# The near inverse of a chunked scan as a running sum with block-diagonal weights, and narrow spreads with 128-column weights

## The diff under test

The near inverse is computed as Q = I + A, Y1 = A2 Q + Q, Y2 = A2 Y1 + Q, W8 = A2 Y2 + Q. A2 is kept as a block-diagonal 128x128 weight for the two heads on the partitions, with zeros set once by GpSimd, so that one matmul of 128 rows does what two of 64 rows did. A2 itself is made without crossing the halves for the second direction. A2T, A4 and Q1 and the raised A2 are no longer made. VectorE adds Q when it keeps Y1, Y2 and W8; ScalarE keeps A2 in two halves of 64 partitions. In the spreads of the steps whose result has 64 columns, a weight of 64 rows and 128 columns stands in place of two weights of 64 columns.

```diff
-            def heads(b, width, lhs, rhs):
+            def heads(b, width, lhs, rhs, crossed=True):
 
                 out = over_banks(b, width)
                 for j in range(NJ):
                     for hp in (LOW, HIGH):
                         mm(out[hp, 0, j], lhs[hp, 0, j], rhs[hp, 0, j], start=True, stop=True)
-                    for hp, to in ((LOW, HIGH), (HIGH, LOW)):
+                    for hp, to in ((LOW, HIGH), (HIGH, LOW)) if crossed else ((LOW, LOW), (HIGH, HIGH)):
                         last = mm(out[to, 1, j], lhs[hp, 1, j], rhs[hp, 1, j], start=True, stop=True)
                 return last
...
+            def blocks_product(name, b, blocks, rhs, width=C):
+
+                out = over_banks(b, width)
+                for j in range(NJ):
+                    for d in range(2):
+                        last = mm(out[:, d, j], blocks[:, d, j].rearrange("p a c -> p (a c)"), rhs[:, d, j],
+                                  start=True, stop=True)
+                last.then_inc(turns_of(name), 1)
...
-                product("A2", prep_bank(s, 0), B1, B2)
-                product("A2T", prep_bank(s, 1), B2, B1)
-
-            def fourths_of_near(s):
-                waits(s, "A2_kept", "A2T_kept")
-                product("A4", prep_bank(s, 0), B4, B3)
-
-            def part_of_near(s):
-                waits(s, "A4_kept", "Q0_kept")
-                product("Q1", prep_bank(s, 0), B4, Q)
+                product("A2", prep_bank(s, 0), B1, B2, crossed=False)
+
+            def two_of_near(s):
+                waits(s, "A2_kept", "Q0_kept")
+                blocks_product("Y1", prep_bank(s, 0), A2, Q)
+
+            def three_of_near(s):
+                waits(s, "Y1_kept")
+                blocks_product("Y2", prep_bank(s, 0), A2, B3)
...
             def inverse_of_near(s):
-                waits(s, "Q1_kept", "A2_raised")
-                product("W8", prep_bank(s, 0), A2I, B3)
+                waits(s, "Y2_kept")
+                blocks_product("W8", prep_bank(s, 0), A2, B3)
...
-                for to, k0, k1, g0, g1 in spread_parts(s):
-                    for hp, rows in ((0, LOW), (1, HIGH)):
-                        last = mm(spread_out(s, d, j)[hp][to], KX[s % 2][rows, d, j, k0:k1],
-                                  RX[s % 2][rows, d, j, columns_after(s)], start=start, stop=False)
+                for hp, rows in ((0, LOW), (1, HIGH)):
+                    last = mm(spread_out(s, d, j)[hp], KX[s % 2][rows, d, j, C:3 * C],
+                              RX[s % 2][rows, d, j, columns_after(s)], start=start, stop=False)
                 return last
...
-                for to, k0, k1, g0, g1 in spread_parts(s):
-                    for hp, rows in ((0, LOW), (1, HIGH)) if d == 0 else ((1, LOW), (0, HIGH)):
-                        last = mm(spread_out(s, d, j)[hp][to],
-                                  GR[rows, j, 2 * d + g0:2 * d + g1, :].rearrange("p a c -> p (a c)"),
-                                  XB[rows, d, j, columns(s)], start=False, stop=stop)
+                for hp, rows in ((0, LOW), (1, HIGH)) if d == 0 else ((1, LOW), (0, HIGH)):
+                    last = mm(spread_out(s, d, j)[hp], GR[rows, j, 2 * d:2 * d + 2, :].rearrange("p a c -> p (a c)"),
+                              XB[rows, d, j, columns(s)], start=False, stop=stop)
                 return last
...
+            def keep_blocks(s, name, dst):
+                act.wait_ge(*turn(name, s))
+                made = over_banks(prep_bank(s, 0), C)
+                A(dst[LOW, :, :, 0, :], made[LOW], ACT.Copy)
+                keep(s, name + "_kept", dst[HIGH, :, :, 1, :], made[HIGH])
...
+            def keep_sum(s, name, dst):
+                dve.wait_ge(*turn(name, s))
+                if name == "Y1":
+                    dve.wait_ge(*turn("Q0_kept", s))
+                tt(dst, over_banks(prep_bank(s, 0), C), Q, ALU.add).then_inc(turns_of(name + "_kept"), 1)
...
-                if i >= 1:
-                    dve.wait_ge(*turn("M2T_raised", i - 1))
-                keep(i, "A2T", B4)
                 if i >= 1:
                     keep_factor(i - 1)
-                keep_raised(i, "A4", 0, B4)
+                keep_sum(i, "Y1", B3)
+                if 1 <= i < STEPS - 1:
+                    stage_reads(i + 1)
+                keep_sum(i, "Y2", B3)
                 if i >= READ_FROM:
                     keep_keys(i)
-                if 1 <= i < STEPS - 1:
-                    stage_reads(i + 1)
                 if i >= 1:
                     keep_spread(i - 1, 0)
-                dve.wait_ge(*turn("Q0_kept", i))
+                keep_sum(i, "W8", W8)
                 keep(i, "MT", B1)
...
-                pool.wait_ge(*turn("far_kept", i))
-                raise_one(i, "A2_raised", A2I, B3, "A2_kept")
```

More of the change, by code:

```diff
@@ L302, in two_blocks @@
         cond_rows = m1.take(D)
-        m1.take(D)
+        A2 = m1.take(2, NJ, 2, C)
         at_h = Places(mem, arena, total)
@@ L341, in two_blocks @@
         EI = ms.take(*pair)
-        B1, B2, B3, B4, Q, A2I = (ms.take(*pair) for _ in range(6))
-        AO = A2I
+        B1, B2, B3, B4, Q, AO = (ms.take(*pair) for _ in range(6))
         WR = ms.take(*triples)
@@ L573, in two_blocks @@
         READ_FROM = 4
-        JOBS = {"prep_made": (("removalsT", "removals", "A2", "A2T", "A4", "Q1", "W8", "M", "MT", "M2", "M2T", "turned",
+        JOBS = {"prep_made": (("removalsT", "removals", "A2", "Y1", "Y2", "W8", "M", "MT", "M2", "M2T", "turned",
                                "M4T"),
-                              ("removalsT", "removals", "A2", "A2T", "A4", "Q1", "keys_turned", "W8", "M", "MT", "M2",
+                              ("removalsT", "removals", "A2", "Y1", "Y2", "keys_turned", "W8", "M", "MT", "M2",
                                "M2T", "X0", "turned", "M4T")),
-                "prep_kept_by_scalar": (("removalsT_copied", "keys_kept", "A2_kept", "Q1_kept", "W8_kept", "M_kept",
+                "prep_kept_by_scalar": (("removalsT_copied", "keys_kept", "A2_kept", "M_kept",
                                          "X0_kept", "M2_kept", "reads_kept"),
-                                        ("removalsT_copied", "A2_kept", "Q1_kept", "keys_kept", "W8_kept", "M_kept",
+                                        ("removalsT_copied", "A2_kept", "keys_kept", "M_kept",
                                          "M2_kept", "X0_kept", "reads_kept")),
-                "prep_kept_by_vector": (("AT_kept", "A_kept", "A2T_kept", "A4_kept", "MT_kept", "M2T_kept", "M4T_kept",
+                "prep_kept_by_vector": (("AT_kept", "A_kept", "Y1_kept", "Y2_kept", "W8_kept", "MT_kept", "M2T_kept", "M4T_kept",
                                          "gram_kept"),
-                                        ("AT_kept", "A_kept", "A2T_kept", "A4_kept", "GU_kept", "MT_kept", "M2T_kept",
+                                        ("AT_kept", "A_kept", "Y1_kept", "Y2_kept", "GU_kept", "W8_kept", "MT_kept", "M2T_kept",
                                          "M4T_kept", "gram_kept")),
-                "prep_kept_by_pool": (("Q0_kept", "far_kept", "A2_raised", "MT_raised", "M2T_raised"),) * 2,
+                "prep_kept_by_pool": (("Q0_kept", "far_kept", "MT_raised", "M2T_raised"),) * 2,
                 "chain_made": (("X1", "X2", "X3", "spread0", "spread1", "state_made"),) * 2,
@@ L977, in heads, with product @@
                         mm(out[hp, 0, j], lhs[hp, 0, j], rhs[hp, 0, j], start=True, stop=True)
-                    for hp, to in ((LOW, HIGH), (HIGH, LOW)):
+                    for hp, to in ((LOW, HIGH), (HIGH, LOW)) if crossed else ((LOW, LOW), (HIGH, HIGH)):
                         last = mm(out[to, 1, j], lhs[hp, 1, j], rhs[hp, 1, j], start=True, stop=True)
                 return last
-            def product(name, b, lhs, rhs, width=C):
-                heads(b, width, lhs, rhs).then_inc(turns_of(name), 1)
+            def product(name, b, lhs, rhs, width=C, crossed=True):
+                heads(b, width, lhs, rhs, crossed).then_inc(turns_of(name), 1)
+            def blocks_product(name, b, blocks, rhs, width=C):
[5 more added lines that the diff above has]
+                last.then_inc(turns_of(name), 1)
             def removals(s):
@@ L1006, in other_removals, with square_of_near @@
                 product("removals", prep_bank(s, 1), reads[:, :, :, FIRST], keys)
-            def squares_of_near(s):
+            def square_of_near(s):
                 waits(s, "A_kept", "AT_kept")
@@ L1081, in third_factor @@
                 solve(s, "X3", MTI, X0)
-            def spread_parts(s):
-                return ((slice(0, P), C, 3 * C, 0, 2),) if width_of(s) == 2 * C else ((LOW, C, 2 * C, 0, 1), (HIGH, 2 * C, 3 * C, 1, 2))
             def spread_out(s, d, j):
@@ L1181, in beside_projection @@
                 if j >= 14:
-                    (removals, squares_of_near, fourths_of_near, part_of_near, inverse_of_near)[j - 14](0)
```

(26 more changed lines are left out.)

## The computation

```python
def rwkv_scan(prep, state0, readout):
    r, kd, v, kk, a, decay, _ = prep
    xs = (shared_dirs(r), per_dir(kd), shared_dirs(v), shared_dirs(kk), per_dir(a), per_dir(decay))

    def step(s, inp):
        r_t, k_t, v_t, kk_t, a_t, w_t = inp
        sa = jnp.einsum("dbhij,dbhj->dbhi", s, kk_t)
        s = (s * w_t[..., None, :] - sa[..., :, None] * (kk_t * a_t)[..., None, :]
             + v_t[..., :, None] * k_t[..., None, :])
        y = jnp.einsum("dbhij,dbhj->dbhi", s, r_t) if readout else None
        return s, y

    return lax.scan(step, state0, xs)
...
    state_c, y_c = rwkv_scan(prep_c, state0, ctx_out)
    _, y_l = rwkv_scan(prep_l, state_c, True)
```

## The kernel as it stood

| what | before |
|---|---|
| time, median of 3 | 1212.7 us |
| the profiled execution: time, span | 1212.71 us, 1210.9 us |
| granted TensorE clock, mean | 0.997 |
| TensorE matmuls busy | 1147.8 us (95%), 10221 instructions |
| VectorE, ScalarE, GpSimd busy | 545.6, 357.5, 128.1 us |
| products of the scan (`heads`): first and last start | 135.3 and 322.5 us |
| a ScalarE copy of 128x512 from PSUM in the scan | 597 ns |
| the same of 64x512 | 598 ns |
| a VectorE copy of 128x512 from PSUM in the scan | 689 ns |

### One profiled run, no edit

How to read it: one execution, slowest core, us unless ns; L and a number is a source line. 1 busy time by engine, 2 the same in 40 slices (tenths; PEclk the granted TensorE clock), 3 DMA queues, 4 the chain that set the end, 5 groups by cost and what they waited for, 6 DMA issues and landing times.

```text
span 1210.9 us, 23528 instructions
## 1 busy us (share of the span) xinstructions
PE 1147.8 (95%) x10221; PEld 781.9 (65%) x10221; DVE 545.6 (45%) x1105; ACT 357.5 (30%) x821; POOL 128.1 (11%) x177
## 2 busy tenths in 40 slices
PE   5999987788899999999999999999999989999997
PEld 3444866677788888888886687667687633333322
DVE  4499434445647999991232801663162130000001
ACT  4336244454413221101102712444420032111102
POOL 0002544444001001120000000000000010000000
PEclk9999999999999999999999999999999999999999
DMA  9981000000366444333542333111345469999993
GB/s 394 407 326 60 2 21 22 13 12 22 108 243 278 147 164 162 136 141 124 186 159 107 132 139 139 70 70 70 147 181 194 176 240 416 422 422 421 421 421 135
DMA packets 28262, 225.50 MB, mean 186 GB/s; under 512 B 3520, under 2 KB 5696, under 8 KB 7808
## 3 DMA queue, kind: packets, MB, share of 16 engines
q1 hardware_dynamic: 27616, 222.17, 47.1%
q0 software_dynamic: 400, 1.52, 0.4%
q10 hardware_dynamic: 144, 0.31, 0.1%
HBM read 220.84 MB, written 1.05 MB: 183 GB/s over the span
## 4 chain that ended last, share of the span: by engine, by line
PE 86%; DVE 7%; issue 3%; ACT 2%; POOL 1%; DMA 1%; SPq 0%; DVEq 0%; ACTq 0%
PE ps L845 25%; PE ps L1605 9%; PE ps L1395 7%; PE ps L1340 6%; PE ps L1441 5%; PE ps L1653 5%; PE ps L977 5%; PE ps L1408 3%; PE ps L1615 2%; PE ps L1493 2%; PE ps L979 2%; PE ps L877 1%; PE ps L1582 1%; DVE mem L2230 1%; PE ps L1356 1%
## 5 line engine op out<-in xcount | busy, mean ns | idle before, releaser
L845 PE MATMUL ps<-mem 128*128 128x256 f32 (+2 forms) x1424 | 350.3, 404 | 1.6 <-DVE mem L2641 1.0
L845 PEld LDWEIGHTS ps<-mem 128*128 128x128 f32 x1424 | 266.3, 189 | 82.3 <-issue 35.7
L2503 DVE SCALAR_TENSOR_TENSOR mem<-ps,mem 128x189 f32<-128x189 f32 (+2 forms) x352 | 148.2, 431 | 12.2 <-ACT mem L1937 1.4
L977 PE MATMUL ps<-mem 64*64 64x64 f32 (+1 forms) x2176 | 96.7, 234 | 18.0 <-issue 5.0
L1605 PE MATMUL ps<-mem 128*34 128x512 f32 x512 | 112.6, 593 | 0.0
L979 PE MATMUL ps<-mem 64*64 64x64 f32 (+1 forms) x2176 | 96.9, 234 | 6.4 <-issue 6.3
L977 PEld LDWEIGHTS ps<-mem 64*64 64x64 f32 x2176 | 82.7, 134 | 29.6 <-issue 9.2
L1717 ACT ACTIVATE mem<-ps 128x512 f32<-128x512 f32 (+4 forms) x110 | 68.5, 640 | 95.1 <-PE ps L979 69.7
L979 PEld LDWEIGHTS ps<-mem 64*64 64x64 f32 x2176 | 82.7, 134 | 10.6 <-issue 10.5
L1395 PE MATMUL ps<-mem 128*128 128x272 f32 x368 | 85.3, 392 | 0.0
L1605 PEld LDWEIGHTS ps<-mem 128*34 128x34 f32 x512 | 29.7, 112 | 79.9 <-issue 79.8
(11 more groups left out here) (323 smaller groups left out, 1339.5 us busy)
## 6 DMA issues: line engine op xcount, KB each, us to landing
mem<-experts SPq DMA_DIRECT2D x96, 1024.0 KB, 14.4
mem<-weights SPq DMA_DIRECT2D x42, 2048.0 KB, 8.0
mem<-late_ada SPq DMA_DIRECT2D x16, 1024.0 KB, 6.8
mem<-weights SPq DMA_DIRECT2D x3, 1536.0 KB, 6.8
mem<-weights SPq DMA_DIRECT2D x8, 512.0 KB, 3.9
mem<-tokens SPq DMA_DIRECT2D x1, 2048.0 KB, 7.9
mem<-mem SPq DMA_DIRECT2D x32, 64.0 KB, 2.1
mem<-consts SPq DMA_DIRECT2D x1, 1519.0 KB, 17.8
```

Source lines behind the costliest of these rows:

```text
L845: last = mm(bank(j % banks)[:, 0:nn], w[:, kc, c * P:(c + 1) * P], rr(kc), start=kc == 0, stop=kc == KD - 1)
L977: mm(out[hp, 0, j], lhs[hp, 0, j], rhs[hp, 0, j], start=True, stop=True)
L2503: n(stt(out=o, in0=src[:, r0 + dy:r1 + dy, c0 + dx:c1 + dx], scalar=prm("ffn_conv", tap * 2 * NG + j), in1=o, op0=ALU.mult, op1=ALU.add))
```

## Timing with the edit

Slower: a run takes 1.8% more time than it did.

The changed kernel takes 1235.3 us (median of 4 runs, 1233.6 to 1236.4) against 1212.7 us: a ratio of 1.0177, 95% interval 1.0157 to 1.0197, or 22.6 us slower. Its profiled execution took 1236.4 us, with a span of 1234.6 us against 1210.9, so the traces show 23.7 us.

A forecast was written before the change was run, and what follows sets the result against it. TensorE was taken to bound the scan. The terms 30 + 8 + 5 - 16 gave +27 us, less a little for fewer instructions, +25: 1238 us, range 1217 to 1257.

The forecast's parts named there:

- 107 ns a matmul: Near inverse: a weight of 128 columns has this floor, so three products take 1.71 us each, 1.24 us more.
- TensorE gets 30 us from the products and 8 from the spreads, 38 in all: Scan: three products cost 3.7 us more a step, 30 us in 8 steps; narrow spreads up to 8 us more.
- Longer products fill waits worth 16 us, against 5 of new ones: TensorE's scan queue: filled waits of about 2 us a step save 16 us; VectorE's order and ScalarE's halved copy cost 5.
- The step ahead of it: Scan: TensorE is busy 10.44 and 9.95 us in two 13 us stretches, so 2.6 to 3.1 us of a step are waits.
- VectorE keeps W8 behind the spread's copy in late steps: VectorE's queue in late steps: with the halved copy of A2 costing ScalarE a second 0.6 us, some 5 us.
- The narrow spreads add up to 8 us, and fewer instructions give back a little: Five steps, four groups each: 0.46 us grows to 0.86, up to 8 us; fewer instructions take +27 to +25.
- the pace of 58 ns for four matmuls: Near inverse before: groups of four 64x64 matmuls follow every 58 ns, so a 64-column product takes 0.47 us.
- The other side: Block weights load at 58 ns, products cost 0.9 us, all hides, halved instructions end some issue waits: 1207 us; faster 0.14.

The follow-up runs named there:

- W8 kept first: The changed kernel with VectorE keeping W8 ahead of the copy of the forward spread in steps 5 to 7: 1231.1 us, ratio 1.0148.
- the run meant to separate them: The kernel before with the narrow spreads' 128-column weights alone, plus a two-column matmul beside each narrow one to restore the instruction count: 1231.8 us, ratio 1.0146.

## Review

### Why the prediction was right, and where a term was off

The time forecast was 1238 us in 1217 to 1257, slower at 0.81; measured 1235.3. The main cause is the one it named: **three products of each step use weights of 128 columns, and such a weight takes 107 ns, which 64 moving columns don't fill.** With the same sum done by 64x64 quarters of the same blocks, the kernel took 1215.4 us, as the kernel before did beside it (1214.6); with 128 moving columns in place of 64 it stayed at 1235.4. By the ratios (1.0177 and 1.0008) the width of the weight is worth some 20 of the 22.6 us.

- *107 ns a matmul, read from sixteen matmuls of 16 columns elsewhere in the program.* It held: 16 block matmuls start within 1.62 to 1.72 us, 108 to 115 ns apart, and with 128 moving columns at most 4 ns more. The Trainium skill, TensorE: Matmul & The Clock Gate, section LDWEIGHTS (loading the stationary operand), gives a load as its columns divided by 1.2 in ns, whatever the number of rows, by which 128 columns are an estimated 107 ns. The spacing of the matmuls agrees for the full array, at 107 ns and at 108 to 115; a load's own record in the trace lasts 191 ns.
- *TensorE gets 30 us from the products and 8 from the spreads, 38 in all.* Its busy time in the scan grew by 39.2 us, but that this is so close is partly luck. With W8 kept first, where the granted clock of the scan stayed at 1.00, it grew by 34.2 us: the matmuls cost some 4 us less than forecast, and the remaining 5 us came with two waits for W8 and a lower clock behind each, which the forecast didn't have.
- *Longer products fill waits worth 16 us, against 5 of new ones.* Idle time of TensorE in the scan fell by 13.2 us net, against 11, and by 16.2 us with W8 kept first. The step ahead of it was wrong: it took stretches of 13 us for steps, while a step lasts 20 to 25 us, so its waits per step were too small (2.6 to 3.1 us; 29.3 us in 8 steps are 3.7). That 2 us a step were filled came out all the same.
- *VectorE keeps W8 behind the spread's copy in late steps.* It did, for two waits of 2.0 us; with the order turned round the kernel took 1231.1 us, about 3.5 us less by the ratios. The forecast had 5 us for this and the halved copy of A2 together; the copy wasn't tried alone. The two profiled executions differ by more, 8.2 us of span, as the clock fell behind both waits in the one and not in the other.
- *GpSimd sets the zeros once.* The sum had nothing for this; the scan's first product waited 1.5 us for GpSimd, against 0.3 before.
- *The narrow spreads add up to 8 us, and fewer instructions give back a little.* This term was mis-sized, and its sign depends on what stands beside it. Put into the kernel before alone, the spreads made it faster by 5 us (1209.5 against 1214.6), although their groups grew as priced; TensorE's waits without a releaser fell from 13.5 to 5.9 us. All of these stand at one place of a block of 256 instructions, 2.2 to 2.8 us behind the start of a transfer of instructions. The forecast took the pace of 58 ns for four matmuls as lasting, and gave some 2 us for the instruction count. In the whole change the products had already slowed the queue, and the spreads cost some 3.5 us there.
- *The other side: all of it hides, 1207 us.* It needed block weights at 58 ns; they are at 108 to 115. Its last part, that the smaller count ends issue waits, was true.

How much of the 5 us of the spreads alone is instruction fetch and how much is waits for evictions that the longer groups fill isn't settled: idle time of TensorE in the scan fell by some 10 us, more than the 7.6 us of issue waits, and the run meant to separate them slowed TensorE in another way.

### What to carry to other kernels

Price a small matmul by the larger of its weight's columns and its moving columns: with weights of 128 columns, 64 and 128 moving columns took 108 to 119 ns a matmul in float32 here, while 256 took 217 (behind the scan of the kernel before, 112 of them start within 24.12 us). Joining two 64x64 blocks into one block-diagonal 128x128 weight halves the instructions, but in float32 with 64 moving columns here it took 1.67 us where quarters, two at a time, took 0.92 and, four at a time, 0.47. Fewer instructions are still worth something where a dense stream of small matmuls waits for nothing that the trace shows: count where in TensorE's queue those waits fall before pricing them at zero. When a copy moves to another engine, look at what stands ahead of it in that engine's queue; here two waits of 2.0 us also cost TensorE some of its clock.

### What the runs showed of the hardware

Instruction fetch seems to hold up TensorE: in the kernel before it shows 21 waits of 0.18 to 1.1 us without a releaser, all at instruction 193 or 194 of a block of 256, 13.5 us in the scan. This is read from their place; no run tested it by itself.

The granted clock fell twice in the scan of the kernel after, behind each of the two 2.0 us waits for W8. The waits in its timeline, and then three stretches (length, busy us, granted clock third from the end):

```profile
304.55 0.27 PE L976 MATMUL ps<-mem 64*64 64x64 f32 x2 [1.98 <-DVE mem L2267]
...
332.21 0.27 PE L976 MATMUL ps<-mem 64*64 64x64 f32 x2 [1.98 <-DVE mem L2267]
```

```profile
300.00:304.00 4.00, 2.57 (x38) 2.31 (x36) 1.43 (x4) 1.02 (x1) 1.31 (x2) 1.00 0.00 0
304.00:308.00 4.00, 3.45 (x87) 3.11 (x90) 1.19 (x2) 0.60 (x1) 1.09 (x1) 0.67 0.02 4
332.00:336.00 4.00, 3.79 (x88) 3.45 (x92) 0.85 (x2) 0.60 (x1) 1.09 (x1) 0.59 0.02 4
```

0.67 and 0.59 are means of a part at 2.4 GHz and a part at 1.2 GHz; in the profile with W8 kept first, the scan has 1.00 throughout. Not each such wait has this behind it. With the products done by quarters the same two waits end at 286.14 and 311.26 us, and the clock fell behind the first alone:

```profile
286.00:290.00 4.00, 3.86 (x88) 3.62 (x91) 0.78 (x2) 0.60 (x1) 1.09 (x1) 0.57 0.02 4
311.00:315.00 4.00, 3.74 (x152) 3.49 (x154) 1.16 (x3) 1.20 (x2) 1.09 (x1) 1.00 0.02 4
```

With 128 moving columns it fell behind the second alone, and the step with the fall lasted 27.6 us, the one without 26.5.

In the kernel with the added two-column matmuls the clock was 0.74 at the end of the scan:

```profile
190.00:320.00 130.00, 117.83 (x3872) 101.80 (x3872) 57.53 (x98) 59.63 (x112) 50.02 (x58) 0.97 0.07 15
320.00:345.00 25.00, 23.16 (x489) 19.12 (x486) 13.08 (x24) 7.45 (x12) 2.19 (x2) 0.74 0.43 131
```

That kernel also showed that four matmul instructions of two columns between wider ones add 0.28 us to a quarter of a group (0.49 against 0.21). Why so much stays open.
